# Three orders changed in a hybrid decoder step: first loads, decay exponentials, last down projection

### What does this kernel compute?

```python
def layer(x, ...):
    n = rmsnorm(x, norm_mix_g)
    cb, cc, ch, q, k, v, g, a_lr, gate_a, gate_b = jnp.split(n @ w_in, SPLIT_POINTS, axis=-1)
    uc, conv_new = causal_dwconv(cc * ch, conv_prev, conv_mix_w)
    y_a = (cb * uc) @ w_conv_out
    logg = jax.nn.log_sigmoid(a_lr @ w_gate_up + b_gate) / GATE_TAU      # decays
    o, S = gla_chunked(q, k, v, logg, gla_prev, chunk)                   # 4 heads, S: 256 x 512 each
    y_b = (rmsnorm(o, gla_norm_g) * jax.nn.silu(g)) @ w_gla_out
    merged = jax.nn.sigmoid(gate_a) * y_a + jax.nn.sigmoid(gate_b) * y_b
    h = x + merged @ w_o
    a, gt = jnp.split(rmsnorm(h, norm_ffn_g) @ w_ffn_up, 2, axis=-1)
    gc, ffn_new = causal_dwconv(gt, ffn_prev, ffn_conv_w)
    return h + (jax.nn.silu(gc + ffn_conv_b) * a) @ w_ffn_down, conv_new, S, ffn_new

y = rmsnorm(layer(x, ...), final_norm_g)      # D_MODEL = 2048, D_FF = 5632
```

### What does the change do?

Three things are reordered, with no arithmetic changed. On an even core the first weight block (V of head 0) is asked for only when row tile 1 of x has landed. On an odd core row tile 4 of x is asked for only when row tile 3 has landed. On an even core the two `g2` steps of head 1 move from the list after the eighth G group to the lists after the eleventh and twelfth. In the last part of the down projection, on all cores, the 64-row tile is taken first of the row tiles instead of last but one, and the two scalings of a finished tile stand behind the second and third sum of the next tile instead of behind both.

```diff
--- before.py
+++ after.py
@@ -423,8 +423,8 @@
         prep = self.prep(0)
         g2 = gates[-2:]
         g1 = [("g1", 1, 0), ("g1", 1, 1)]
-        self.pend = [prep[:2], prep[2:3], prep[3:4], prep[4:5], g1] + [[it] for it in prep[5:7]] + [g2]
-        self.pend += [[it] for it in prep[7:-1]] + [[prep[-1], ("smp_first",)]]
+        self.pend = [prep[:2], prep[2:3], prep[3:4], prep[4:5], g1] + [[it] for it in prep[5:-1]]
+        self.pend += [[prep[-1], g2[0]], [g2[1], ("smp_first",)]]
 
     def catch_up(self):
 
@@ -625,16 +625,15 @@
             for ti in range(R.NO):
                 self.add("D", p, ti, 0, banks=(held[ti] if ti < 4 else self.nbank(8),), blk=b)
             rest = [self.next_blk() for _ in range(3)]
-            self.last = list(range(R.NO - 2)) + [R.NO - 1, R.NO - 2]
+            self.last = [R.NO - 1] + list(range(R.NO - 1))
             for x, ti in enumerate(self.last):
                 before = self.last[x - 1]
                 for g in range(1, 4):
                     self.add("D", p, ti, g, banks=(self.nbank(8),), blk=rest[g - 1])
                     if g == 1 and x:
                         self.add("fin_a", before)
-                if x:
-                    self.add("fin_b", before, 0)
-                    self.add("fin_b", before, 1)
+                    elif x:
+                        self.add("fin_b", before, g - 2)
             ti = self.last[-1]
             self.add("fin_a", ti)
             self.add("fin_b", ti, 0)
@@ -1993,6 +1992,8 @@
                 q.wait_ge(S.x[K.xbuf[2]], K.x_at[2])
             elif i == 4 and not R.NPRE:
                 q.wait_ge(S.w[P.slots[0][0]], K.ring_at[0])
+            elif i == 4:
+                q.wait_ge(S.x[K.xbuf[3]], K.x_at[3])
             load_x(i)
     sp.dma_start(out=L.maskp[:], in_=C.maskp_d).then_inc(S.maskp, 16)
     sp.dma_start(out=L.masks[:], in_=C.masks_d).then_inc(S.masks, 16)
@@ -2156,7 +2157,7 @@
             self.xbuf = [0, 1, 2, 3, 4, 0, 1, 4, 0] + [(i + 1) % 2 for i in range(len(R.TILES))]
         else:
             self.xbuf = [i % 5 for i in range(len(R.TILES))]
-        self.after_x = {0: 1, 1: 4, 4: 14, 5: 16} if R.NPRE else {1: 8, 2: 10}
+        self.after_x = {0: 1, 1: 4, 4: 14, 5: 16} if R.NPRE else {0: 1, 1: 8, 2: 10}
         self.x_at = [16 * (1 + sum(self.xbuf[j] == b for j in range(i))) for i, b in enumerate(self.xbuf)]
         self.before = [max([j for j in range(i) if self.xbuf[j] == b], default=None) for i, b in enumerate(self.xbuf)]
         self.ring_at, seen = [], [0] * NSLOT
```

### Where does the old version spend its time?

How to read it: one execution, slowest core, us unless ns; L and a number is a source line. 1 busy time by engine, 2 the same in 40 slices (tenths; PEclk the granted TensorE clock), 3 DMA queues, 4 the chain that set the end, 5 groups by cost and what they waited for, 6 DMA issues and landing times.

```text
span 2524.6 us, 37840 instructions; the slowest of 8 cores (2497.3 to 2524.6 us)
## 1 busy us (share of the span) xinstructions
PE 2450.8 (97%) x14012; PEld 1284.1 (51%) x14012; DVE 1051.8 (42%) x2054; ACT 685.1 (27%) x1330; POOL 151.1 (6%) x285
## 2 busy tenths in 40 slices
PE   5999999999999999999999999999999999999997
PEld 3455454544555555555544555455545554554553
DVE  5425353535454232222233644534533453445357
ACT  5444444532212212000023522022202220220233
POOL 0000000000000000000000000000000000000000
PEclk9999999999999999999999999999999999999998
DMA  9414544445776565633253333332244224433334
GB/s 233 95 34 93 134 102 134 91 111 125 179 191 168 150 167 139 155 59 66 51 147 67 55 63 72 67 67 51 47 76 84 51 48 78 81 70 67 67 70 160
DMA packets 85461, 250.38 MB, mean 99 GB/s; under 512 B 8180, under 2 KB 10340, under 8 KB 82694
## 3 DMA queue, kind: packets, MB, share of 16 engines
q0 software_dynamic: 40464, 144.79, 32.5%
q1 hardware_dynamic: 44808, 103.08, 12.4%
HBM read 345.72 MB, written 46.52 MB: 155 GB/s over the span
## 4 chain that ended last, share of the span: by engine, by line
PE 93%; ACT 2%; DMA 2%; DVE 2%; issue 2%; SPq 0%; DVEq 0%; ACTq 0%
PE ps L915 87%; DMA a_S<-sgla 1%; PE ps L1102 1%; PE ps L1095 1%; DMA a_xb<-xo 1%; PE ps L1071 1%; PE ps L928 1%; PE ps L1082 1%; ACT L1224 1%; ACT a_Ao L1224 0%; PE ps L941 0%; PE ps L1079 0%; PE ps L1183 0%; DVE a_nT L1493 0%; DVE a_zx L1493 0%
## 5 line engine op out<-in xcount | busy, mean ns | idle before, releaser
L915 PE MATMUL ps<-a_nT,ring 128*128 128x406 bf16 (+3 forms) x4224 | 757.7, 337 | 1.9 <-ACT a_ogT L1224 1.4
L915 PE MATMUL ps<-a_n2T,ring 128*128 128x406 bf16 (+1 forms) x4224 | 727.6, 334 | 0.0
L915 PEld LDWEIGHTS ps<-a_nT,ring 128*128 128x128 bf16 x4224 | 407.0, 98 | 332.0 <-issue 25.2
L915 PEld LDWEIGHTS ps<-a_n2T,ring 128*128 128x128 bf16 x4224 | 408.5, 97 | 318.1 <-issue 1.6
L915 PE MATMUL ps<-ring,a_actb 128*128 128x512 bf16 (+1 forms) x1728 | 358.4, 380 | 0.0
L2107 POOL DMA_DIRECT2D ring<-wflat x280 | 150.2, 545 | 2287.8 <-PE ps L915 2236.7
L915 PEld LDWEIGHTS ps<-ring,a_actb 128*128 128x128 bf16 (+1 forms) x1728 | 159.2, 99 | 198.2 <-issue 13.4
L1493 DVE TENSOR_TENSOR a_z<-a_z,ps 128x512 f32<-128x512 f32 x216 | 147.4, 687 | 247.9 <-PE ps L915 246.2
L1496 DVE TENSOR_SCALAR a_gc<-a_gte,sb_cst 128x404 f32<-128x404 f32 (+3 forms) x176 | 66.8, 380 | 368.4 <-ACT a_gte L1224 368.2
L1224 ACT ACTIVATE a_asb<-ps 128x406 bf16<-128x406 f32 (+1 forms) x132 | 66.9, 507 | 516.8 <-PE ps L915 516.8
L1499 DVE SCALAR_TENSOR_TENSOR a_gc<-a_gte,sb_cst,a_gc 128x404 f32<-128x404 f32 (+3 forms) x352 | 188.5, 535 | 37.7 <-DVE a_gc L1496 0.9
(11 more groups left out here) (128 smaller groups left out, 1405.6 us busy)
## 6 DMA issues: line engine op xcount, KB each, us to landing
ring<-wflat POOLq DMA_DIRECT2D x272, 512.0 KB, 7.4
a_S<-sgla SPq DMA_DIRECT2D x64, 512.0 KB, 5.8
o_glas<-a_S SPq DMA_DIRECT2D x64, 512.0 KB, 3.6
a_xb<-xo SPq DMA_DIRECT2D x9, 1024.0 KB, 11.5
a_z<-xo SPq DMA_DIRECT2D x9, 1024.0 KB, 16.5
y<-a_z SPq DMA_DIRECT2D x18, 512.0 KB, 3.1
o_glap<-a_U SPq DMA_DIRECT2D x4, 512.0 KB, 2.8
ring<-wflat POOLq DMA_DIRECT2D x8, 256.0 KB, 8.7
```

Of the source, the lines that this page charges most:

```text
L915: ins = pe.matmul(ps[p0:p0 + M, b, 0:N], lhsT=lhs(kc), rhs=rhs(kc), start=kc < split, stop=kc >= kcn - split)
```

### How long did it take before?

| what | us |
|---|---|
| median of three runs | 2525.39 (2523.30 to 2527.14) |
| profiled execution, own time | 2525.72 |
| its span, slowest core (core 4) | 2524.6 |
| spans of even cores 0, 2, 4, 6 | 2521.3, 2520.2, 2524.6, 2517.3 |
| spans of odd cores 1, 3, 5, 7 | 2501.8, 2497.3, 2504.4, 2500.0 |
| TensorE busy | 2450.8 (97%) |
| VectorE, ScalarE busy | 1051.8, 685.1 |
| TensorE's share of the chain that ended last | 93% |
| one load of a function table on ScalarE | 1.28 |
| one scaling of 128x1024 in the last down part, VectorE | 1.24 |
| one square of 128x512 there, ScalarE | 0.63 |

### What happened to the run time?

Change in run time: +0.25%.

The changed kernel takes 2529.85 us (median of all 20 runs) against 2524.28 us for the kernel before on the same chip. The ratio is 1.0025, with a 95% interval of 1.0015 to 1.0034: it is slower by about 0.25%.

What follows compares the result with a forecast made beforehand. TensorE was taken to bound the kernel, with an even core setting the end. Terms: -4.4 (end) - 1.7 (start) + 2.5 (middle) = -3.6 us, to 2521.8; range 2518.5 to 2525.5.

Steps and rivals of the forecast that it cites:

- The start: Up to V's first group on even cores: starts some 1.5 us earlier, gain 1.7 us, between -1 and 3.4.
- The middle: Around the twelfth group and first sample states: 7.5 us charged against 5.0 saved, so 2.5 us lost.
- The old loss: At the last small scores: 3.31 us wait and the slow group behind (4.60 against some 2.9) go, 5.0 us.
- The end: Behind TensorE's end: with the 64-row tile first, about 3.1 us to the root, a gain of 4.4 us.
- sentence for the other side: V weights past 31, row tiles late, costing 4 us; middle loses 5; end near 2530; slower given 0.05.

### Why was the prediction wrong?

The main cause of the measured outcome is that two parts of the change, the later request for V's weights and the moved decay exponentials, cost time on the even cores, which set the end. Asking for V's weights only when row tile 1 is in moves the first G group, as a mean of these cores, from 77.59 to 80.74 us, and the moved exponentials lengthen the stretch behind it from 122.57 to 127.35 us. That is 7.9 us, against 3.9 us saved at the end. With both parts put back, the kernel ran at 0.9985 of the time before (0.9975 to 0.9995); with the change whole, at 1.0025 (1.0015 to 1.0034). With one of them put back it ran at 1.0014 and 1.0018, so that each costs by itself.

**The start, forecast as a gain of 1.7 us, was a loss of 3.15 us: the step that failed.** The prediction let the weights land at 28 to 29 us, V's first group start 1.5 us earlier, and the next row tile be ready at once. On core 4 the weights were asked for 7.4 us later (11.31 against 3.87) and their transfer still took about 20 us, so they landed at 31.22. The rows that came early met no weights: TensorE stood idle for 9.67 us up to that point. And row tile 4, which is asked for only when the weights are in, slid with them: its issue ended at 31.48 instead of 24.77, and ScalarE waited 8.73 us for it. V's first group came 1.1 us late, the third 2.3 us, the first G group 2.8 us on that core. The prediction knew the wait of row tile 4 for the weights, but charged it nothing. With V's weights asked for at once and the rest of the change kept, the first G group was back at 78.20 us. The kernel gained only 1.3 us of span by it; in its trace a product of the sample states near 430 us waits 3.1 to 3.6 us for its load instead of 1.3 to 1.8. With the exponentials put back as well, the same edit gained 4.3 us.

**The middle, forecast as a loss of 2.5 us, lost 4.8 us: mechanism right, size too small.** The old loss went as forecast: 3.31 us of waiting and 1.7 us of a group at the lower clock (granted clock 0.62 from 187 to 190 us in the kernel before). Against these 5.0 us the prediction charged 7.5 for the new wait, the clock behind it and a table load saved; the marks make it 9.8 (5.0 + 4.8). The wait was sized at 7.3 us and is 8.15. ScalarE's work ends 7.29 us after TensorE's last G group, as forecast, though with three table loads and not four; the 0.86 us of VectorE's copies behind it were left out. (The forecast's own four loads, four exponentials and two copies come to 11 us, and not to about 10.) The K group behind the wait took 5.60 us against 2.96, so 2.6 us, with the granted clock still at 0.50 until 205 us. The saved table load gave back only 0.46 us: from the second K group to the third pass 4.18 us instead of 4.64. With the exponentials put back alone the stretch took 122.33 us. With the sample states moved away from there instead, the 8.15 us went and 2.5 to 3.1 us of waiting stayed, for copies of the chain behind the same exponentials; the fourth K group came 127.91 us after the first G group, against 135.61. But the sample states then ended later, and that kernel lost the gain again between 955 and 1015 us.

The Trainium skill, page "ScalarE: Activation LUTs", section "Rules for kernel authors", advises to do all work of one table set before switching to another. The trace agrees: the change parts two pairs of exponentials by one copy, with a table load on either side of it, and three loads of 1.28 us stand between 190.46 and 197.42. The section "What ACT_TABLE_LOAD costs" of that page of the Trainium skill puts a switch at a load of about 1283 ns and a drain of about 1380 ns. Here only the load is seen: the copy ahead ends at 190.45 and the exponential starts at 191.76, 1.31 us later.

**The end, forecast as a gain of 4.4 us, gave 2.2 us by its mechanism and 3.9 us in all.** The prediction let the last add begin as TensorE ends, so that 3.1 us would pass to the last scaling; it was 5.32. VectorE lags: three adds, two scalings, a reduction and a wait of 0.77 us for the root fill 5.11 us for each tile (adds at 2509.80 and 2514.91), and the last add starts 2.6 us after TensorE's end. From that end to the end of the last scaling it is 7.80 to 7.82 us on every even core in all kernels with the new order, and 9.97 before. The other 1.7 us lie behind the last scaling, where the prediction expected nothing, and come with the odd cores' new wait (below).

The sum was forecast at -3.6 us; the marks give +3.15 + 4.78 - 0.52 - 2.16 - 1.70 = +3.55 us of span, where the -0.52 is the long stretch between, most of it the 0.46 us of the saved table load. The prediction's own sentence for the other side, weights past 31 us and the row tiles behind them late, with a middle that loses 5, to end near 2530, is what happened, and slower was given a chance of only 0.05. Its reason was not quite the one that held: the transfer was not slowed by the row tiles ahead of it, it was asked for later.

### What carries over to other kernels?

Delaying a transfer so that another one lands earlier pays only if the consumer can work with the early one alone; trace first what else is queued behind the delayed transfer's arrival. When a piece of work is moved in an engine's strict order, list what stands behind its new place on that engine and on the engines that wait for it: the wait of 3.31 us here became one of 8.15. And follow a repair to the end of the kernel: moving the sample states out of that wait gained 7.7 us there, about one of them only put off, and lost 6.8 us some 750 us later. A gain at the end of a kernel is counted from the engine that is last in its queue there, not from the end of TensorE.

### What did the runs show of the hardware that was not expected?

The closing of the program on the even cores became shorter by an edit that is not in their own path. The kernel before with only the new last part, and the changed kernel with V's weights and the exponentials both put back, differ only in the two lines by which an odd core waits for row tile 3 before it asks for row tile 4. From the last scaling to the end of the span the even cores took 8.38 us without these lines and 6.58 with them, and 6.5 to 6.7 in every kernel that has them. In the waits of SyncE's queue at the end (engine and line, what it waited for, total, times, longest), core 4, first without these lines, then with them:

```profile
SPq L2189 <- SPq L2189: 2.1, 1, 2.1
```

```profile
SPq L2191 <- PEq L2191: 0.2, 1, 0.2
```

The wait of 2.1 us of SyncE's queue for itself at the end of the program is gone. The programs of the even and the odd cores are two branches of one kernel, and these lines change its length; whether it is the place of the last instructions that matters was not tried, and the cause stays open.
